# Down products and scatter of an expert round moved behind the up products of the next round

## The edit

The part of a round before the hidden rows stays in its place. `down` and `scatter` of round n-1 now come in round n: `down` right behind the two `up` of round n, and `scatter` behind the gathers and the transposes of round n. Round 0 has no `down` and no `scatter`; the last round does its own behind those of the round before it. The loads of the down weights move one round on (the last of them behind the two loads of the gate weights), the token numbers of the slots are copied to a tile of their own (`slot_tok`), and VectorE makes the picks of the next gather after the adds.

```diff
@@ SyncE
-            with sp.Fori(1, (more + 1) * STEPS) as i:
-                expert_step(i, (i % STEPS) * 4)
+            load_up(1, 4)
+            with sp.Fori(2, (more + 1) * STEPS) as i:
+                load_up(i, (i % STEPS) * 4)
+                load_down(i - 1, ((i - 1) % STEPS) * 4)
 
             sp.wait_ge(up_done[0], (more + 1) * (2 * STEPS))
             gw_v = ple_gate[0].rearrange("(k p) n -> p k n", k=KD)
             for e in range(2):
                 sp.dma_start(gate_w[e], gw_v[:, 4 * e:4 * e + 4, :]).then_inc(gate_loaded, 16)
+            load_down(more * STEPS + STEPS - 1, 4 * STEPS - 4)
@@ ScalarE
                 silu(0)
                 silu(1)
+                if not first:
+                    rows_high(n - 1)
                 if not last:
                     gathered(n + 1, 0)
                     gathered(n + 1, 1)
...
                 if not last:
                     gathered(n + 1, 2)
                     gathered(n + 1, 3)
-                high(0, 0)
-                high(0, 1)
-                high(1, 0)
-                high(1, 1)
+                else:
+                    rows_high(n)
@@ VectorE
+            def expert_step(n, expert, first=False, last=False):
+
+                if not first:
+                    places(n - 1)
+                    dve.wait_ge(scat_ready, 2 * n)
                 dve.wait_ge(slots_ready, 4 * n + 4)
...
+                nc.vector.tensor_copy(slot_tok, slots[:, :, 1]).then_inc(tok_moved, 1)
...
+                if not first:
+                    rows_low(n - 1)
+                    add(n - 1, acc_added)
                 if not last:
+                    dve.wait_ge(tok_moved, n + 1)
+                    dve.wait_ge(table_ps, n + 2)
+                    slot_values()
+                    picks(expert, pick, pick_ready, PAIRED)
                     picks(expert, pick_bf, pick_bf_ready)
...
+                else:
+                    dve.wait_ge(tok_moved, n + 1)
+                    places(n)
+                    rows_low(n)
+                    add(n, acc_last)
@@ TensorE
                 def up(j, ks):
 
+                    if not first:
+                        pe.wait_ge(acc_added, KD * n - (6, 1)[j])
...
                 up(1, range(KD))
-                pe.wait_ge(acc_added, KD * n + 1)
...
+                if not first:
+                    down_all(n - 1)
                 if not last:
+                    pe.wait_ge(acc_added, KD * n + 1)
                     pe.wait_ge(pick_ready, 3 * n + 6)
                     gather_next(0)
                     gather_next(1)
@@
                 if not last:
                     gather_next(2)
                     gather_next(3)
-                    pe.wait_ge(hidT_ready, n + 1)
+                pe.wait_ge(hidT_ready, n + 1)
+                if not last:
                     pe.wait_ge(pick_bf_ready, 3 * n + 6)
                     slot_table(expert)
-                else:
-                    pe.wait_ge(hidT_ready, n + 1)
-                pe.wait_ge(w2_loaded[0], 32 * (n + 1))
-                down(0, 0)
-                down(0, 1)
-                pe.wait_ge(w2_loaded[1], 32 * (n + 1))
-                for half in range(2):
-                    pe.wait_ge(y_high, 4 * n + half + 1)
-                    pe.wait_ge(y_low, 4 * n + half + 1)
-                    down(1, half)
...
+                if not first:
+                    scatter_all(n - 1)
+                if last:
+                    down_all(n)
+                    pe.wait_ge(acc_added, KD * n + KD + 1)
+                    scatter_all(n, final=True)
```

More of the change, by code:

```diff
@@ L186, in trunk_step @@
         slots = zv(keep + 726, 4).rearrange("p (j f) -> p j f", j=2)
+        slot_tok = zv(keep + 1562, 2)
         iota_slot = zv(keep + 730, SLOTS)
@@ L322, in trunk_step @@
         slots_ready = sem("slots_ready")
+        tok_moved = sem("tok_moved")
         dve_rounds = sem("dve_rounds")
@@ L495, in _, with load_up @@
             first_expert_load(2)
-            def expert_step(n, expert):
+            def load_up(n, expert):
                 for j in range(2):
@@ L502, in expert_step, with load_down @@
                         sp.dma_start(dst, wv[ds(expert + 2 * j + e, 1)].rearrange("o p n -> (o p) n")).then_inc(s, 16)
+            def load_down(n, expert):
                 for j in range(2):
@@ L800, in _, with expert_step @@
             nc.scalar.preload_act_table(ACT.Silu)
-            def expert_step(n, last=False):
+            def expert_step(n, first=False, last=False):
                 def silu(j):
@@ L810, in hidden_T, with rows_high @@
                         .then_inc(hidT_ready, 1)
[L812 to L815, removed]
+                def rows_high(m):
+                    for j in range(2):
+                        for half in range(2):
+                            act.wait_ge(y_ps, 4 * m + 2 * j + half + 1)
+                            nc.scalar.activation(ysplit[:, j, 0, 512 * half:512 * half + 512], PS[:, 5 + half, :], ACT.Copy)\
+                                .then_inc(y_high, 1)
                 silu(0)
                 silu(1)
+                if not first:
+                    rows_high(n - 1)
                 if not last:
@@ L825, in expert_step @@
                     gathered(n + 1, 3)
-                high(0, 0)
-                high(0, 1)
-                high(1, 0)
-                high(1, 1)
+                else:
+                    rows_high(n)
             act.wait_ge(rounds_ready, 1)
             more = act.value_load(rounds_i[0:1, 0:1], min_val=0, max_val=MAX_ROUNDS - 1)
-            with act.Fori(0, more * STEPS + STEPS - 1) as i:
+            expert_step(0, first=True)
+            with act.Fori(1, more * STEPS + STEPS - 1) as i:
                 expert_step(i)
@@ L1222, in _, with places, rows_low, add @@
             dve.wait_ge(shared_added, 3)
-            def expert_step(n, expert, last=False):
+            def places(m):
+                dve.wait_ge(acc_added, KD * m + KD + 1)
+                for j in range(2):
+                    nc.vector.tensor_scalar(scat[:, j, :], iota_tok, slot_tok[:, j:j + 1], None, ALU.is_equal)\
+                        .then_inc(scat_ready, 1)
+            def rows_low(m):
+                for j in range(2):
+                    for half in range(2):
+                        dve.wait_ge(y_high, 4 * m + 2 * j + half + 1)
+                        c = slice(512 * half, 512 * half + 512)
+                        nc.vector.tensor_tensor(ysplit[:, j, 1, c], PS[:, 5 + half, :], ysplit[:, j, 0, c].bitcast(F32),
+                                                ALU.subtract).then_inc(y_low, 1)
+            def add(m, signal):
+                for q in range(KD):
+                    dve.wait_ge(scat_ps, KD * m + q + 1)
+                    nc.vector.tensor_tensor(accT[:, q, :], accT[:, q, :], PS[:, SCAT_BANK[q], 0:TOK], ALU.add).then_inc(signal, 1)
+            def expert_step(n, expert, first=False, last=False):
+                if not first:
+                    places(n - 1)
+                    dve.wait_ge(scat_ready, 2 * n)
                 dve.wait_ge(slots_ready, 4 * n + 4)
[L1227 to L1230, removed]
+                nc.vector.tensor_copy(slot_tok, slots[:, :, 1]).then_inc(tok_moved, 1)
                 for j in range(2):
@@ L1235, in expert_step @@
                                                    op0=ALU.mult, op1=ALU.mult).then_inc(hid_ready, 1)
[L1236 to L1241, removed]
-                    for half in range(2):
[L1244 to L1251, removed]
+                if not first:
+                    rows_low(n - 1)
+                    add(n - 1, acc_added)
                 if not last:
+                    dve.wait_ge(tok_moved, n + 1)
+                    dve.wait_ge(table_ps, n + 2)
+                    slot_values()
+                    picks(expert, pick, pick_ready, PAIRED)
                     picks(expert, pick_bf, pick_bf_ready)
-            with dve.Fori(0, STEPS - 1) as i:
+                else:
[3 more added lines that the diff above has]
+                    add(n, acc_last)
+            expert_step(0, 8, first=True)
+            with dve.Fori(1, STEPS - 1) as i:
                 expert_step(i, 4 * i + 8)
@@ L1606, in _ @@
             shared_tile(3)
-            pe.sem_inc(acc_added, 1)
+            pe.sem_inc(acc_added, KD + 1)
             def gather(n, g):
@@ L1655, in turn_hidden, with down @@
                     ins.then_inc(hidT_ps, 1)
-                def down(j, half):
+                def down(m, j, half):
+                    if half == 0:
+                        pe.wait_ge(w2_loaded[j], 32 * (m + 1))
+                    if j:
+                        pe.wait_ge(y_high, 4 * m + half + 1)
+                        pe.wait_ge(y_low, 4 * m + half + 1)
                     for k in range(2):
@@ L1667, in gather_next, with scatter @@
                     gather(n + 1, g)
-                def scatter(q, j):
```

(24 more changed lines are left out.)

## What the kernel has to compute

```python
def expert_block(args):
    tok_b, w_b, e = args
    xb = h[tok_b]
    a = xb @ exp_w1[e]                  # 1024 -> 256
    g = xb @ exp_w3[e]                  # 1024 -> 256
    return ((jax.nn.silu(a) * g) @ exp_w2[e]) * w_b[:, None]   # 256 -> 1024
...
routed = jax.ops.segment_sum(y_slots.reshape(n_slots, -1), slot_tok, num_segments=t)
shared = (jax.nn.silu(h @ sh_w1) * (h @ sh_w3)) @ sh_w2
return (routed + shared).astype(h.dtype)
```

## Baseline

| what | value |
|---|---|
| median of three runs | 853.74 us |
| profiled execution, its time | 855.53 us |
| profiled execution, its span | 853.5 us |
| granted clock of TensorE | 0.997 |
| TensorE busy (PE) | 821.0 us, 96% of the span |
| VectorE busy (DVE) | 381.2 us, 45% |
| ScalarE busy (ACT) | 272.7 us, 32% |
| chain that ended last | PE 86%, DVE 8%, DMA 2%, ACT 2% |
| `up` (L1645), x1024 | 223.7 us |
| `down` (L1661), x512 | 113.7 us |
| `gather` (L1614), x640 | 85.0 us |
| `scatter` (L1675), x512 | 80.5 us |
| HBM read over the span | 245.62 MB |

### One profiled run, no edit

How to read it: one execution, slowest core, us unless ns; L and a number is a source line. 1 busy time by engine, 2 the same in 40 slices (tenths; PEclk the granted TensorE clock), 3 DMA queues, 4 the chain that set the end, 5 groups by cost and what they waited for, 6 DMA issues and landing times.

```text
span 853.5 us, 13556 instructions
## 1 busy us (share of the span) xinstructions
PE 821.0 (96%) x5015; PEld 567.8 (67%) x5015; DVE 381.2 (45%) x851; ACT 272.7 (32%) x507; POOL 33.3 (4%) x50
## 2 busy tenths in 40 slices
PE   4999899999999999999999999999999999999997
PEld 4999799989978654654654654654654654654596
DVE  6435575757658714314314314414414404404585
ACT  2335456744436521211211211211211220220363
POOL 1111100000002210000000000000000000000000
PEclk9999999999999999999999999999999999999998
DMA  7596424537854089999999999999999999999201
GB/s 234 166 261 199 155 81 151 168 130 260 329 179 149 1 324 384 423 386 383 424 385 383 424 382 382 424 385 380 424 385 382 424 383 379 424 387 377 110 1 63
DMA packets 66041, 249.01 MB, mean 292 GB/s; under 512 B 5856, under 2 KB 37040, under 8 KB 41440
## 3 DMA queue, kind: packets, MB, share of 16 engines
q1 hardware_dynamic: 64848, 244.70, 72.9%
q0 software_dynamic: 1152, 3.95, 1.6%
q10 hardware_dynamic: 16, 0.02, 0.0%
HBM read 245.62 MB, written 3.03 MB: 291 GB/s over the span
## 4 chain that ended last, share of the span: by engine, by line
PE 86%; DVE 8%; DMA 2%; ACT 2%; SPq 1%; issue 1%; ACTq 0%; PEldq 0%; DVEq 0%
PE PS L1645 26%; PE PS L1376 20%; PE PS L1661 13%; PE PS L1675 9%; PE PS L1614 9%; PE PS L1760 2%; DMA weight_ring<-in_w_in_dram 1%; PE PS L1654 1%; DMA expert_ring<-in_ln_in_b_dram 1%; PE PS L1622 1%; DVE xs L915 1%; PE PS L1341 1%; DVE parts L1206 1%; PE PS L1348 1%; DVE split L951 1%
## 5 line engine op out<-in xcount | busy, mean ns | idle before, releaser
L1645 PE MATMUL PS<-expert_ring,z 128*64 128x512 f32 x1024 | 223.7, 594 | 0.0
L1376 PE MATMUL PS<-parts,split 128*128 128x320 f32 x1344 | 199.5, 310 | 2.7 <-DVE parts L1066 1.2
L1376 PEld LDWEIGHTS PS<-parts,split 128*128 128x128 f32 x1344 | 197.2, 188 | 4.2 <-issue 3.2
L1645 PEld LDWEIGHTS PS<-expert_ring,z 128*64 128x64 f32 x1024 | 71.9, 137 | 139.1 <-issue 138.8
L1661 PE MATMUL PS<-expert_ring,z 128*64 128x512 f32 x512 | 113.7, 596 | 0.8 <-ACT z L809 0.8
L951 DVE TENSOR_TENSOR split<-weight_ring,split 128x512 fp32r<-128x512 f32 x106 | 73.5, 705 | 78.5 <-ACT split L643 78.4
L1246 DVE TENSOR_TENSOR split<-PS,split 128x512 fp32r<-128x512 f32 x64 | 44.3, 692 | 142.3 <-ACT split L814 141.9
L643 ACT ACTIVATE split<-weight_ring 128x512 fp32r<-128x512 f32 x112 | 69.6, 631 | 101.6 <-PE PS L1376 87.1
L805 ACT ACTIVATE z<-PS 128x256 f32<-128x256 f32 x32 | 12.3, 384 | 276.2 <-PE PS L1645 276.2
L1233 DVE SCALAR_TENSOR_TENSOR z<-PS,z 128x256 f32<-128x256 f32 x32 | 15.5, 485 | 182.3 <-ACT z L805 182.3
L1614 PEld LDWEIGHTS PS<-marks,parts 128*128 128x128 f32 x640 | 78.7, 191 | 14.0 <-issue 13.8
(11 more groups left out here) (232 smaller groups left out, 541.1 us busy)
## 6 DMA issues: line engine op xcount, KB each, us to landing
expert_ring<-in_exp_w_dram SPq DMA_DIRECT2D x192, 1024.0 KB, 10.0
weight_ring<-in_w_in_dram SPq DMA_DIRECT2D x36, 512.0 KB, 4.5
weight_ring<-in_w_out_dram SPq DMA_DIRECT2D x8, 512.0 KB, 5.1
expert_ring<-in_ple_w_gate_dram SPq DMA_DIRECT2D x2, 2048.0 KB, 10.2
weight_ring<-in_w_branch_a_dram SPq DMA_DIRECT2D x4, 512.0 KB, 4.3
weight_ring<-in_w_branch_b_dram SPq DMA_DIRECT2D x4, 512.0 KB, 4.7
weight_ring<-in_shared_w_dram SPq DMA_DIRECT2D x4, 512.0 KB, 7.5
xs<-in_x_prompt_dram SPq DMA_DIRECT2D x2, 512.0 KB, 4.2
```

Source lines behind the costliest of these rows:

```text
L1376: ins = pe.matmul(out, w[:, wp, :], xT[:, xp, k0 + k, :], start=(start and k == 0 and (wp, xp) == (0, 0)), stop=(stop and k == 3 and wp == 1))
L1645: ins = pe.matmul(PS[c, 2 + j, :], xgT[:, k, P * j + 64 * e:P * j + 64 * e + 64], w13(j, e, k), start=(k == 0), stop=(k == KD - 1))
```

## Timing with the edit

New time over old: 1.0046, so close to no change.

| what | before | after |
|---|---|---|
| median | 855.06 us (9 runs, 853.44 to 855.31) | 857.96 us (9 runs, 856.64 to 861.72) |
| ratio, 95% interval | | 1.0046 [1.0031, 1.0062] |
| profiled execution, its span | 853.5 us | 855.2 us |
| granted clock of TensorE | 0.997 | 0.997 |
| TensorE busy | 821.0 us | 817.1 us |

The kernel became slower: the medians differ by 2.9 us (0.34%), the means of the same runs, 854.63 and 858.58 us, by 3.9 us (0.46%), as the ratio has it. The profiled execution of after took 857.31 us. TensorE has as many instructions as before (5015 products), and it is 3.9 us less busy although the span is longer: products did not become dearer, TensorE stood still.

The account below looks back on a forecast made before the run. The prediction took TensorE as the limit in the expert rounds. Minus 1.0 us (last round), minus 1.5 (loop) and plus 1.5 (round 1 stall) made about 1 us less: 852.6 us, range 849.8 to 855.6.

Parts of the forecast that it names:

- TensorE is the limit in the rounds: Expert rounds: TensorE busy for all of 320 to 500 us; DMA engines nearly full, share 0.96, but no product waits.
- That is a stall of 1.1 to 1.9 us: Round 1, second pair of up products: waits once for weights that arrive at 327.5 to 328.3 us; plus 1.5 us put down.
- The deadline: Round 1: up products start at 319.51 us and need their second pair of weights 6.9 us later, at 326.4.
- The loop's gain: Loop: down follows up in the same form, one break of about 0.1 us less a round, 15 times, minus 1.5 us.
- The last round's gap ahead of the transposes: Last round: down products of round 14 fill TensorE's 1.01 us stop for the gating on VectorE, minus 1.0 us.
- the 0.76 us behind them: Last round: the 0.77 us wait for the turned hidden rows stays, since the scatter now stands behind the same wait.
- late down weights in the last round: Last round: down weights queued behind 4 MB of gate weights may come 3 to 4 us late, giving about 856.5 us.

## Looking back

### Why the prediction was wrong

The change moves the down products and the scatter of an expert round behind the up products of the next round; it was forecast about 1 us faster, 852.6 us within 849.8 to 855.6, and became slower, by 2.9 us by the medians (855.06 to 857.96 us) and 3.9 us by the means (ratio 1.0046). The main cause is that TensorE stands still for 4.0 us in round 1, waiting for up weights. With those loads left out (round 1 used the weights of round 0) the kernel took 853.72 us, a ratio to before of 0.9997 [0.9988, 1.0005], and no wait for weights came up in a later round; and 3.63 us of products added at the end of round 0 cost nothing (1.0036 [1.0024, 1.0048] with them, 1.0046 without).

- **"TensorE is the limit in the rounds" was right for the loop and wrong at its start.** Without `down` and `scatter`, round 0 ends some 12 us earlier. The ring holds one round of weights, so the loads for round 1 can't start before the first `up` of round 0 is through. TensorE uses up a pair's 4 MB in 6.9 us and the DMA engines bring them in 10; only the products behind `up` make up for that. The steady rounds have those products, round 0 lost them.
- **"That is a stall of 1.1 to 1.9 us" is the main step that failed: right in its mechanism, mis-sized by a factor of 2.7 (1.5 us put down, 4.0 measured).** It foresaw that the second pair of up products of round 1 waits for its weights, divided the 8.39 MB of both pairs by 395 or 411 GB/s, and came to 20.4 to 21.2 us from the first issue to the last weights. After the change, the products started 23.8 us after the first issue (305.72 to 329.53). At 426 GB/s, which the stretch shows, the bytes alone are 19.7 us; the other 4.1 us are the start (issue at 305.72, full rate from 308) and the time from the last bytes to the first product (the rate falls at 327, the product starts at 329.53). A rate averaged over a stretch of back-to-back loads holds neither. The deadline was nearly right: forecast at 19.3 us after the issue, met by the trace at 19.6 (318.4 plus 6.9, less 305.72). 23.8 less 19.6 is 4.2 us, and 4.0 were seen.
- The Trainium skill, in "DMA: Bandwidth & Descriptors", section "Anatomy of one DMA — SWDGE (gpsimd) path", gives about 2.0 us of fixed cost beside bytes over 436 GB/s, most of it completion. That is another issuing path than SyncE's here; by it the loads would take 21.2 us, an estimate. The trace agrees that there is such a cost and shows it larger for eight loads in a row: 4.1 us beside the bytes at 426 GB/s, 4.6 at 436.
- **The loop's gain was under-sized, on the good side.** One break of form less per round was put at 0.1 us, 1.5 us in all. A round went from 31.74 us (mean of rounds 1 to 14) to 31.59 us (mean of rounds 2 to 14): 0.16 us, 2.1 us in these 13 rounds. The forecast counted the end of a series of paired products, and that is what it measured: `up` to what follows became 0.10 us shorter. It left out the start of the next series, which went too: `down` became 0.06 us shorter although what follows it is still of another form.
- **The last round's gap ahead of the transposes (minus 1.0 us) went as forecast,** and the 0.76 us behind them stayed as forecast.
- **The term left out of the sum, late down weights in the last round, is the second step that failed.** They were named as the way to a slower result, at 3 to 4 us, and put at nothing in the sum; they came true at half that price. The last `down` took 8.85 us to the scatter, against 7.03 before: 1.8 us. With the loads of these weights moved ahead of the gate weights the wait fell from 1.61 to 0.48 us, while the profile had put it down to VectorE. The time fell only by about 0.9 us (ratio 1.0036 [1.0025, 1.0047] against 1.0046 [1.0031, 1.0062]), inside the intervals; the traces have the rounds 1.2 us shorter.

The sum with the measured terms: plus 4.0 (round 1), plus 1.8 (last round), minus 1.0 (gap gone), minus 2.1 (loop) is plus 2.7 us. From the first up product to the first product behind the rounds, the two profiles have 507.58 us (296.69 to 804.27) and 510.38 us (295.53 to 805.91), plus 2.8. The whole spans of these two differ by only 1.7 us, since the part ahead of the rounds was 1.2 us shorter in the profile after; in the runs of the experiments it took 296.5 to 297.0 us, so that is no gain of the change. The medians have plus 2.9 and the means plus 3.9 us; what makes the other 1 us of the means is open.

Put into the forecast, the terms give 852.6 plus 2.5 (stall), plus 1.8 (late down weights), minus 0.6 (loop), 856.3 us. The rest is mostly its starting point: it counted from 853.74 us, the median of three runs (less 1.0 that is 852.7, not 852.6), and that of nine is 855.06.

With both waits taken away (no up weights loaded for round 1, the last down weights ahead of the gate weights) the kernel took 852.73 us, ratio 0.9979 [0.9971, 0.9988]: the order itself is worth about 1.8 us by the ratio. The rounds alone were 2.9 us shorter in its profile (504.66 us against 507.58), of which 0.7 us was lost again behind them, where TensorE stood still 0.95 us because the gate weights came later. So part of the order's gain went to the next load in the queue.

### What to carry to other kernels

Moving work one round on in a loop is judged at its two ends as well as in its middle: the first round loses the products that covered the next loads, and the last round gains loads that stand behind others. Where each load waits for its buffer, take the time from issue to first use from the trace, not bytes over the mean rate, and compare it with the products that are left in between. A saturated engine has little to win by a new order (0.16 us of 31.7 here), so a single wait at an end can cost more than the whole loop gives.

### What the runs showed of the hardware

- Eight loads of 1 MB, issued as their places came free, took 23.8 us from the first issue to the product that needed the last of them, 4.1 us more than their bytes at 426 GB/s. It was 23.8 us again (307.13 to 330.91) where products had been added ahead of the wait. The kernel after and the one with only the last down weights moved show the same waits in round 1 (1.05 and 2.97, 1.09 and 2.97 us).
- A series of paired 32-bit products costs TensorE about 0.10 us more where products of another form follow than where the same form goes on (`up`: 13.89 against 13.79 us), and about 0.06 us more where it starts behind another form (`down`: 7.04 against 6.98 us).
- The changed kernel spread over 5.1 us (856.64 to 861.72), the one before over 1.9 us in nine runs and 2.7 us in 29. Without the loads of round 1 the spread was 2.7 us, with both waits taken away 1.8 us (11 runs each). That fits a wait in round 1 that is longer in some executions, but only one execution of each is profiled, so it is not shown; the longest run (861.72 us) also has the lowest mean granted clock of the nine, 0.994 against 0.995 to 0.999.
